# Layer norm of the output rows: centring moved to ScalarE by way of PSUM, shift moved to GpSimd

**Profiler page.** How to read it: one execution, slowest core, us unless ns; L and a number is a source line. 1 busy time by engine, 2 the same in 40 slices (tenths; PEclk the granted TensorE clock), 3 DMA queues, 4 the chain that set the end, 5 groups by cost and what they waited for, 6 DMA issues and landing times.

```text
span 728.4 us, 11345 instructions; the slowest of 8 cores (724.4 to 728.4 us)
## 1 busy us (share of the span) xinstructions
PE 644.4 (88%) x3150; PEld 287.8 (40%) x3210; DVE 428.0 (59%) x672; ACT 378.5 (52%) x658; POOL 236.3 (32%) x245
## 2 busy tenths in 40 slices
PE   3898979959979978999999999879999999999990
PEld 1343324424434444444443344324444444444440
DVE  4755778723453578888888888602222222226997
ACT  0566774664533368878878788873222222222332
POOL 4663324544440114211111111113344444442433
PEclk9999999969998989999999999999999999999996
DMA  8973044302221000010000000000655544503533
GB/s 242 304 239 102 14 103 118 101 7 74 66 83 34 29 3 0 3 59 1 2 1 1 2 1 1 1 1 1 202 173 174 165 128 138 141 7 107 183 145 144
DMA packets 26636, 60.14 MB, mean 83 GB/s; under 512 B 3152, under 2 KB 14928, under 8 KB 26448
## 3 DMA queue, kind: packets, MB, share of 16 engines
q1 hardware_dynamic: 26144, 58.96, 26.7%
q10 hardware_dynamic: 432, 0.45, 0.3%
HBM read 48.85 MB, written 8.39 MB: 79 GB/s over the span
## 4 chain that ended last, share of the span: by engine, by line
PE 66%; DVE 11%; issue 10%; ACT 8%; DMA 3%; POOL 1%; DVEq 0%; SPq 0%; ACTq 0%; POOLq 0%
PE ps L645 28%; PE ps L879 9%; PE ps L844 6%; PE ps L892 6%; PE ps L918 4%; PE ps L914 4%; ACT tmp L1058 3%; PE ps L930 2%; DMA wst<-xTc 2%; PE ps L660 2%; DVE xTb L1323 2%; DVE xTb L1308 2%; ACT ZA L1024 2%; DVE ZA L1220 1%; DVE mx L1270 1%
## 5 line engine op out<-in xcount | busy, mean ns | idle before, releaser
L645 PE MATMUL ps<-xTb,wbf 128*128 128x512 bf16 x874 | 208.4, 388 | 14.2 <-ACT tmp L1012 4.5
L1058 ACT ACTIVATE tmp<-ps 128x512 bf16<-128x512 f32 (+1 forms) x320 | 159.0, 531 | 41.9 <-PE ps L879 19.1
L645 PEld LDWEIGHTS ps<-xTb,wbf 128*128 128x128 bf16 x896 | 87.1, 99 | 118.8 <-issue 21.6
L879 PE MATMUL ps<-qT,kT 97*128 97x512 bf16 (+1 forms) x320 | 109.9, 349 | 21.9 <-ACT tmp L1058 17.0
L1270 DVE TENSOR_REDUCE mx<-ps 128x2 f32<-128x1024 f32 x96 | 113.6, 1215 | 5.2 <-PE ps L844 3.4
L892 PE MATMUL ps<-tmp,Vp 128*128 128x512 bf16 (+3 forms) x299 | 96.4, 346 | 0.3
L1294 DVE SCALAR_TENSOR_TENSOR Vp<-Vp,ps 128x512 f32<-128x512 f32 x32 | 22.0, 688 | 126.6 <-PE ps L918 126.6
L844 PE MATMUL ps<-kT,qT 96*128 96x512 bf16 (+2 forms) x320 | 89.9, 350 | 2.8 <-DVE mx L1270 1.9
L598 POOL TENSOR_TENSOR tmp<-tmp,ZA 128x512 f32<-128x512 f32 x16 | 20.2, 1265 | 193.3 <-ACT tmp L1067 190.5
L1274 DVE TENSOR_REDUCE mx<-ps 128x1 f32<-128x128 f32 (+3 forms) x128 | 56.7, 484 | 37.8 <-PE ps L847 37.2
L879 PEld LDWEIGHTS ps<-qT,kT 97*128 97x128 bf16 x320 | 30.9, 97 | 96.7 <-issue 84.6
(11 more groups left out here) (142 smaller groups left out, 849.8 us busy)
## 6 DMA issues: line engine op xcount, KB each, us to landing
wst<-w_g SPq DMA_DIRECT2D x36, 512.0 KB, 4.1
out<-xTb SPq DMA_DIRECT2D x15, 512.0 KB, 2.7
wst<-w_o SPq DMA_DIRECT2D x8, 512.0 KB, 6.9
qT<-x SPq DMA_DIRECT2D x8, 512.0 KB, 6.7
wst<-xTc SPq DMA_DIRECT2D x7, 512.0 KB, 8.9
qT<-xTc SPq DMA_DIRECT2D x6, 512.0 KB, 10.3
wst<-w_v SPq DMA_DIRECT2D x4, 512.0 KB, 6.9
qT<-nmT SPq DMA_DIRECT2D x128, 0.2 KB
```

The source lines that it names most:

```text
L645: i = e.matmul(dst, lhsT=lhsT[:, dk, :], rhs=xTb[:, dk, ts(tc)], start=dk == 0, stop=dk == 7)
L879: i = e.matmul(ps[:, slot % 2, c0:512], lhsT=kT[0:97, h, j * 128:(j + 1) * 128], rhs=qT[0:97, h, c * 512 + c0:(c + 1) * 512], start=True, ...
L1058: e.activation(out=PT[slot % NP][:, c0:512], in_=ps[:, slot % 2, c0:512], func=AF.Exp, scale=QSCALE).then_inc(a_exp, 1)
```

**Starting point.**

| | us |
|---|---|
| median of 3 runs | 731.0 (729.54 to 732.96) |
| the profiled execution's own time | 730.13 |
| span of its slowest core (core 2) | 728.4 |
| spans of the eight cores | 724.4 to 728.4 |
| VectorE busy over the span | 428.0 (59%) |
| ScalarE's pass for the squares (L1084), mean of one | 1.15 |
| granted TensorE clock, mean of the slowest core | 0.967 |

**Computes.**

```python
def layer_norm(x, g, b):
    xf = x.astype(jnp.float32)
    mu = jnp.mean(xf, axis=-1, keepdims=True)
    xc = xf - mu
    var = jnp.mean(xc * xc, axis=-1, keepdims=True)
    y = xc * lax.rsqrt(var + LN_EPS) * g.astype(jnp.float32) + b.astype(jnp.float32)
    return y.astype(x.dtype)
...
    merged = (jax.nn.sigmoid(g_a) * jnp.einsum('bsc,cd->bsd', y_a, w_oa[l])
              + jax.nn.sigmoid(g_b) * jnp.einsum('bsc,cd->bsd', y_b, w_ob[l]))
    x = layer_norm(DN_ALPHA * x + jnp.einsum('bsd,de->bse', merged, w_out[l]), ln_g[l], ln_b[l])
```

**Patch.** ScalarE makes a second pass over each row: it adds the negative mean and writes the centred row in float32 back into the two PSUM banks that the row came from. VectorE's second pass is dropped; its third now reads the centred row from PSUM, multiplies by the inverse deviation and by the gain, and writes SBUF. GpSimd adds the shift in SBUF for rows 0 to 14, each one after it has taken the power for the row that follows; for row 15 VectorE adds it, in two halves. A row's DMA starts after that add. TensorE may write a pair of banks again only after VectorE's last read from it (`v_g` in place of `v_r`), and VectorE no longer waits for GpSimd's last merge add before the first row.

```diff
@@ -484,7 +483,10 @@
                     w.wait_ge(v_r, t + 1)
                     load_rows(t + NX)
                 for n, cs in enumerate(halves(t)):
-                    w.wait_ge(v_b, t + n + 1)
+                    if t < 15:
+                        w.wait_ge(g_o, t + 1)
+                    else:
+                        w.wait_ge(v_b, n + 1)
                     e.dma_start(out=out[t * 128:(t + 1) * 128, cs], in_=rr[t % NR][:, cs]).then_inc(d_out[t % NR], 16)
             for i in range(NR):
                 w.wait_ge(d_out[i], 16 * ((15 - i) // NR + 1) + (16 if i == 15 % NR else 0))
@@ -634,6 +636,9 @@
                 e.tensor_scalar(out=rf, in0=ssq, scalar1=4096.0 * LN_EPS, scalar2=None, op0=ALU.add).then_inc(g_rf, 1)
                 w.wait_ge(g_rf, 2 * t + 1)
                 e.tensor_tensor(out=rf, in0=rf, in1=nhalf[:, 0:1], op=ALU.pow).then_inc(g_rf, 1)
+                if t >= 1:
+                    w.wait_ge(v_g, t)
+                    e.tensor_tensor(out=rr[(t - 1) % NR], in0=rr[(t - 1) % NR], in1=lnB, op=ALU.add).then_inc(g_o, 1)
 
 
         def tensor(e):
@@ -923,7 +928,7 @@
             w.wait_ge(v_m, 64)
             for t in range(16):
                 w.wait_ge(g_add, 28 + t // 4 + 1)
-                w.wait_ge(v_r, t - 3)
+                w.wait_ge(v_g, t - 3)
                 b = 2 * (t % 4)
                 for half in range(2):
                     for kc in range(8):
@@ -1083,6 +1088,9 @@
                 w.wait_ge(a_sq, t)
                 e.activation(out=junk, in_=rr[t % NR], func=AF.Square, bias=mean, scale=1.0,
                              accum_out=ssq).then_inc(a_sq, 1)
+                b = 2 * (t % 4)
+                e.activation(out=ps[:, b:b + 2, :].rearrange("p a b -> p (a b)"), in_=rr[t % NR], func=AF.Identity, bias=mean,
+                             scale=1.0).then_inc(a_c, 1)
 
 
         def vector(e):
@@ -1296,7 +1304,6 @@
                 e.scalar_tensor_tensor(out=TB[it % 3], in0=TB[it % 3], scalar=1.0, in1=ps[:, b + 3, :], op0=ALU.add,
                                        op1=ALU.mult).then_inc(v_m, 1)
 
-            w.wait_ge(g_add, 32)
             for t in range(17):
                 if t < 16:
                     mean, ssq, rf, sm = rstat[t % NR]
@@ -1310,18 +1317,20 @@
                                            op0=ALU.mult, op1=ALU.add, accum_out=sm).then_inc(v_r, 1)
                     w.wait_ge(v_r, t + 1)
                     e.tensor_scalar(out=mean, in0=sm, scalar1=-1.0 / 1024, scalar2=None, op0=ALU.mult).then_inc(v_mean, 1)
-                    w.wait_ge(g_ln, 1)
-                    w.wait_ge(v_mean, t + 1)
-                    e.scalar_tensor_tensor(out=t1[t % 3], in0=rr[t % NR], scalar=mean, in1=lnG, op0=ALU.add,
-                                           op1=ALU.mult).then_inc(v_t1, 1)
                 if t >= 1:
                     mean, ssq, rf, sm = rstat[(t - 1) % NR]
-                    w.wait_ge(v_t1, t)
+                    b = 2 * ((t - 1) % 4)
+                    w.wait_ge(g_ln, 1)
+                    w.wait_ge(a_c, t)
                     w.wait_ge(g_rf, 2 * t)
-                    w.wait_ge(d_ln, 32)
-                    for cs in halves(t - 1):
-                        e.scalar_tensor_tensor(out=rr[(t - 1) % NR][:, cs], in0=t1[(t - 1) % 3][:, cs], scalar=rf, in1=lnB[:, cs],
-                                               op0=ALU.mult, op1=ALU.add).then_inc(v_b, 1)
+                    for n, cs in enumerate(halves(t - 1)):
+                        src = ps[:, b + n, :] if t == 16 else ps[:, b:b + 2, :].rearrange("p a b -> p (a b)")
+                        e.scalar_tensor_tensor(out=rr[(t - 1) % NR][:, cs], in0=src, scalar=rf, in1=lnG[:, cs], op0=ALU.mult,
+                                               op1=ALU.mult).then_inc(v_g, 1)
+            w.wait_ge(d_ln, 32)
+            for n, cs in enumerate(halves(15)):
+                w.wait_ge(v_g, 16 + n)
+                e.tensor_tensor(out=rr[15 % NR][:, cs], in0=rr[15 % NR][:, cs], in1=lnB[:, cs], op=ALU.add).then_inc(v_b, 1)
 
         with nc.Block() as block:
             @block.sync
```

More of the change, by code:

```diff
@@ L265, in build @@
         TB = [Vp[:, i * 2048 + 1024:i * 2048 + 2048].bitcast(F32) for i in range(3)]
-        t1 = [Vp[:, i * 2048:(i + 1) * 2048].bitcast(F32) for i in range(3)]
         lnG, lnB = Vp[:, 6144:8192].bitcast(F32), Vp[:, 8192:10240].bitcast(F32)
@@ L291, in build @@
         g_kpe, g_mask = sem("g_kpe"), sem("g_mask")
-        g_cast, g_const, g_rot, g_rs, g_vn, g_uz, g_ya, g_add, g_ln, g_rf = (sem(n) for n in (
-            "g_cast", "g_const", "g_rot", "g_rs", "g_vn", "g_uz", "g_ya", "g_add", "g_ln", "g_rf"))
+        g_cast, g_const, g_rot, g_rs, g_vn, g_uz, g_ya, g_add, g_ln, g_rf, g_o = (sem(n) for n in (
+            "g_cast", "g_const", "g_rot", "g_rs", "g_vn", "g_uz", "g_ya", "g_add", "g_ln", "g_rf", "g_o"))
         p_tab, a_tab, v_tab = sem("p_tab"), sem("a_tab"), sem("v_tab")
@@ L302, in build @@
             "a_sin", "a_lat", "a_r", "a_k", "a_vv", "a_qn", "a_v", "a_zb", "a_u", "a_za"))
-        a_exp, a_ln, a_rd, a_m, a_sq = (sem(n) for n in (
-            "a_exp", "a_ln", "a_rd", "a_m", "a_sq"))
+        a_exp, a_ln, a_rd, a_m, a_sq, a_c = (sem(n) for n in (
+            "a_exp", "a_ln", "a_rd", "a_m", "a_sq", "a_c"))
         v_rope, v_rw, v_zero, v_one, v_cn, v_kpe, v_k, v_vv, v_qn, v_qx, v_b2 = (sem(n) for n in (
             "v_rope", "v_rw", "v_zero", "v_one", "v_cn", "v_kpe", "v_k", "v_vv", "v_qn", "v_qx", "v_b2"))
-        v_v1, v_st, v_ag, v_mix, v_yb, v_max, v_nm, v_nt, v_o, v_m, v_r, v_mean, v_t1, v_b = (sem(n) for n in (
-            "v_v1", "v_st", "v_ag", "v_mix", "v_yb", "v_max", "v_nm", "v_nt", "v_o", "v_m", "v_r", "v_mean", "v_t1", "v_b"))
+        v_v1, v_st, v_ag, v_mix, v_yb, v_max, v_nm, v_nt, v_o, v_m, v_r, v_mean, v_g, v_b = (sem(n) for n in (
+            "v_v1", "v_st", "v_ag", "v_mix", "v_yb", "v_max", "v_nm", "v_nt", "v_o", "v_m", "v_r", "v_mean", "v_g", "v_b"))
         pieces = []
```

**Estimate beforehand.** The prediction took VectorE to set the output stage's end before the change and TensorE, 3.46 us a row, after it; -7.4 - 0.9 + 1.8 = -6.5 us gave 724.5 us, range 721.0 to 731.0.

**Outcome.** Run time went down by 1.0%.

The changed kernel took 721.57 and 723.84 us in the two runs that are compared, against a median of 730.42 us (728.96 to 732.96, five runs) for the kernel before: ratio 0.9896, 95% interval [0.9863, 0.9928], so 5.3 to 10.0 us were gained and 7.6 is the middle. (Three more runs, of 758.28 to 803.94 us, are left out: in them one die was granted a lower mean TensorE clock, 0.845 to 0.933 against 0.973 to 0.981 on the other, as it was in two runs of the kernel before.) The profiled execution took 721.57 us; its slowest core is core 6, span 720.0.

What follows compares the result with a forecast made beforehand.

Steps and rivals of the forecast that it cites:

- TensorE paces the last stage: Output stage: without its 1.28 us pass VectorE needs 2.69 us a row, less than TensorE's 3.46, so TensorE sets the pace.
- GpSimd being held off: Output stage: GpSimd's first small operation stretches to 1.11 us only beside two-SBUF-input VectorE passes; with PSUM it stays 0.23.
- The rival that the pass from PSUM holds GpSimd off as well: Output stage: GpSimd needs 4.3 us a row and paces it, about 737 us; slower had chance 0.14 overall.
- The earlier start of VectorE on the last row: Output stage, last row: VectorE's pass starts near 711.9 us instead of 719.33, 7.4 us earlier.
- The shorter small operation: Tail: GpSimd's first small operation takes the short 0.23 us, which saves 0.9 us.
- ScalarE's second pass: Output stage: about 1.15 us beside the first pass, 2.5 in all, under 3.46; mostly hidden in the tail.
- GpSimd's row: Output stage: small operations of 0.23 and 0.56, an add of 2.34 and some 0.3 between make 3.4 us a row.
- The term that was mis-sized: Tail: two half-row adds of 0.7 us after the scaling, perhaps waiting for GpSimd's own add, cost 1.4 to 2.3 more.

**Why the prediction was right, and where its sizes were off.**

The forecast was 724.5 us, 6.5 less than before; the two runs compared took 721.57 and 723.84, and the ratio says 5.3 to 10.0 us less.

**The main cause: VectorE lost a pass of 1.28 us a row and TensorE paces the last stage now.** Before, VectorE needed 3.99 us a row (128 tokens, 16 rows in all) for its three passes and TensorE 3.46, so VectorE started on the last row 7.63 us after TensorE's last product; now it starts 0.24 us after it, and the rows come every 3.46 us. That it is the moved pass, and not the way through PSUM by itself or something ahead of the stage, was shown by a kernel that kept the way through PSUM but let VectorE add the shift to every row: its rows took 3.77 us and it gained 0.32% of the time instead of 1.04%. By the stage alone (from TensorE's first output product to the end), which took 72.1 us before, it came to 70.2 and the changed kernel to 66.55: 3.7 of the 5.6 us hang on the add being on GpSimd. The other 1.9 came with the new order of VectorE's passes. There the trace shows 0.22 us a row less, 0.16 of it where the second pass no longer needs the row's fresh mean; that this is the reason was read from the trace and not tested by itself.

**The step that could have turned the sign, GpSimd being held off, came out as forecast.** The prediction took from one stretched operation (1.11 us instead of 0.23, ending just behind a VectorE pass with two SBUF inputs) that the two engines take turns, and that a pass with one input from PSUM would not do it. The trace of the changed kernel has a 1.28 us pass from PSUM wholly inside a 2.36 us add of GpSimd. Neither is stretched: the pass takes 1.28 without the add too, and a GpSimd pass of that size took 2.34 in another stage. With the centred row put in SBUF instead, and every engine left with the same passes, the kernel was slower than before, ratio 1.0052: VectorE's pass swelled to 2.75 us under the add, GpSimd's next operation to 1.07 behind the pass, and a row took 4.19 us. So the 11.4 us between those two kernels (10.8 by the last stage alone) are what PSUM as the place of the centred row is worth. The rival that the pass from PSUM holds GpSimd off as well, with about 737 us, is refuted for this form of pass.

The Trainium skill, on the page "SBUF — State Buffer", section "Who interferes with whom", says that a VectorE instruction with at most one SBUF input, outside the two-port modes, does not contend with GpSimd, and that one with two SBUF inputs contends with a GpSimd instruction that reads SBUF. It calls the shared pair of ports an exclusive lock and says that issue order decides who blocks. The traces agree: no stretch with one tensor input from PSUM, 2.75 us instead of 1.28 with both from SBUF, and a wait on either side according to who had begun. The hold is not quite the whole of the later instruction: the pass that started under the add ended 1.06 us behind it, 0.22 less than its own 1.28.

**The terms of the sum.** The earlier start of VectorE on the last row was forecast as -7.4 us; against the last product it came 7.63 - 0.24 = 7.4 earlier. The shorter small operation was forecast as -0.9 and measured 1.11 - 0.22 = 0.9. ScalarE's second pass was to be hidden, and was: 1.10 us, and it ended at 713.00 on the last row, before GpSimd's power at 713.07. GpSimd's row was forecast as 3.4 us with an add of 2.34; the add took 2.36, and taking it out altogether left the row period at 3.46.

**The term that was mis-sized is the end.** Forecast were 1.4 to 2.3 us more for two half-row adds behind the scaling and a possible wait; measured were 2.7: 1.2 for the adds themselves (without the wait, scaling and adds take 2.61 us where the kernel before had 1.41 for its two half-row passes), 0.74 for the first one's wait on GpSimd's last add, and 0.77 from the last stores, which now run beside the store of the row before (issued at 715.45, theirs from 716.00 us). That last part was not in the forecast. In a kernel without GpSimd's adds the wait and the late store were both gone, and the stage was 1.5 us shorter. With this end the stage on the profiled core gained -7.4 - 0.9 + 2.7 = -5.6 us, from 72.1 to 66.55, a little less than the 6.5 that was forecast.

**What stays open.** The stage gained 5.6 us, the ratio says 7.6 with an interval from 5.3 on, and only two runs of the changed kernel stand behind it. Nothing ahead of the last stage was changed, yet there the stage began at 652.3 to 656.3 us on the cores of the profiled execution of before, and at 650.3 to 653.5 after; in the kernel with no add on GpSimd, which is the same up to there, it began at 649.6 to 658.0. So such starts scatter by more than the 2 us in question, and these are not claimed as an effect of the change. A mean over the eight cores takes most of that scatter out. By it 17 further runs of the kernel before spanned 725.1 us (724.5 to 726.0 from run to run), the two of the changed kernel 718.6 and 719.3: 6.2 less, close to the 5.5 of the stage by the same mean. That both runs came out below 724.5 us, although the stage gained less than forecast, is thus at least in part luck: it hangs on where the stage began.

**What to carry to other kernels.**

When two engines share work on the same rows, look at the operands as well as at the lengths: a pass of VectorE that takes one of its two tensors from PSUM ran beside GpSimd, and the same pass from SBUF took turns with it, which here was the difference between 1% faster and 0.5% slower. A pass is worth moving until the next engine paces the stage (here TensorE with 3.46 us a row, 0.5 below VectorE's 3.99), so the gain is about the rows times that difference (measured 7.4 us), not the rows times the pass. Price the end by itself: what is hidden while rows flow (GpSimd's add, the store of the row before) stood in the open behind the last row and cost 1.5 us.

**What was not expected of the hardware.**

- The hold goes both ways and shows in the profile as a longer duration, not as a wait: VectorE's 1.28 us pass became 2.75 under a GpSimd add, its 0.68 us half-row add became 1.42, and GpSimd's 0.22 us operation on one element per partition became 1.07 behind a VectorE pass. A group whose mean is far above its shortest member (1.04 against 0.23 us for that operation in the kernel before) is worth a look at what ran beside it.
- The two last stores, of 256 KB each, took 2.8 us instead of 2.1 where a store of 512 KB had been issued 0.55 us ahead of the first of them, and not 3.28.
